# Masked heads: the value products of two heads alternate between two halves of one PSUM bank

**Profiler page.** One profiled execution on the slowest core, in us unless ns is written; L12 is line 12 of the kernel. 1 busy time (PEld: TensorE's weight loads), 2 busy tenths in 40 slices (PEclk: granted clock), 3 DMA queues, 4 the chain that ended last, 5 costly groups with the idle time before them and its releaser, 6 DMA issues.

```text
span 2898.6 us, 34682 instructions
## 1 busy us (share of the span) xinstructions
PE 2819.1 (97%) x13227; PEld 2305.5 (80%) x13227; DVE 1583.0 (55%) x2156; ACT 1119.7 (39%) x1535; POOL 38.8 (1%) x36
## 2 busy tenths in 40 slices
PE   9999999999999998999999999999999899999998
PEld 7987778888889777888887878888878568788886
DVE  5377745446535765554567655434563445644344
ACT  3145434334313652542342444322443544533222
POOL 2000000000200000000000000000000000000000
PEclk9999999999999999999999999999999999999999
DMA  4211223332332113333233323333332113233322
GB/s 154 90 56 44 78 82 100 88 101 82 107 90 65 50 59 87 87 98 101 85 105 107 109 69 102 91 109 89 99 88 60 30 44 111 72 94 93 108 77 83
DMA packets 468130, 249.91 MB, mean 86 GB/s; under 512 B 21222, under 2 KB 463551, under 8 KB 467903
## 3 DMA queue, kind: packets, MB, share of 16 engines
q1 hardware_dynamic: 468031, 248.54, 29.4%
HBM read 246.41 MB, written 2.10 MB: 86 GB/s over the span
## 4 chain that ended last, share of the span: by engine, by line
PE 90%; DVE 6%; ACT 2%; issue 1%; DMA 1%; DVEq 0%; SPq 0%; ACTq 0%
PE M L681 25%; PE M L683 25%; PE M L682 25%; DVE w_lo L1960 1%; PE M L754 1%; PE M L755 1%; PE M L756 1%; PE A L874 1%; PE A L811 1%; PE A L842 1%; PE A L886 1%; PE A L855 0%; PE A L827 0%; PE A L681 0%; PE A L1154 0%
## 5 line engine op out<-in xcount | busy, mean ns | idle before, releaser
L681 PE MATMUL M<-h_hi,w_hi 128*128 128x512 f32 x2280 | 898.4, 394 | 2.7 <-DVE w_lo L1960 2.3
L682 PE MATMUL M<-h_lo,w_hi 128*128 128x512 f32 x2280 | 889.5, 390 | 0.0
L683 PE MATMUL M<-h_hi,w_lo 128*128 128x512 f32 x2280 | 889.1, 390 | 0.0
L1389 ACT ACTIVATE w_hi<-stage 128x1024 fp32r<-128x1024 f32 (+4 forms) x512 | 500.5, 1020 | 740.4 <-PE M L683 660.3
L1960 DVE TENSOR_TENSOR w_lo<-stage,w_hi 128x1024 fp32r<-128x1024 f32 (+4 forms) x512 | 594.3, 1199 | 112.7 <-ACT w_hi L1389 112.0
L681 PEld LDWEIGHTS M<-h_hi,w_hi 128*128 128x128 f32 x2280 | 428.9, 188 | 98.2 <-issue 5.6
L682 PEld LDWEIGHTS M<-h_lo,w_hi 128*128 128x128 f32 x2280 | 429.0, 188 | 90.4 <-issue 2.6
L683 PEld LDWEIGHTS M<-h_hi,w_lo 128*128 128x128 f32 x2280 | 428.9, 188 | 90.5
L681 PE MATMUL M<-hid_hi,w_hi 128*128 128x512 f32 x704 | 274.6, 390 | 6.9 <-DVE hid_lo L2094 6.9
L682 PE MATMUL M<-hid_lo,w_hi 128*128 128x512 f32 x704 | 273.9, 389 | 0.0
L683 PE MATMUL M<-hid_hi,w_lo 128*128 128x512 f32 x704 | 273.9, 389 | 0.0
(11 more groups left out here) (438 smaller groups left out, 3324.6 us busy)
## 6 DMA issues: line engine op xcount, KB each, us to landing
stage<-in_w_up SPq DMA_DIRECT2D x88, 512.0 KB, 4.3
stage<-in_ffn_w_gate_up SPq DMA_DIRECT2D x88, 512.0 KB, 4.0
stage<-in_w_in SPq DMA_DIRECT2D x80, 512.0 KB, 4.2
stage<-in_w_down SPq DMA_DIRECT2D x32, 384.0 KB, 3.6
stage<-in_ffn_w_down SPq DMA_DIRECT2D x32, 384.0 KB, 3.6
stage<-in_od_w_in SPq DMA_DIRECT2D x21, 512.0 KB, 3.9
stage<-in_w_down SPq DMA_DIRECT2D x32, 320.0 KB, 3.5
stage<-in_ffn_w_down SPq DMA_DIRECT2D x32, 320.0 KB, 3.3
```

Source lines behind the costliest of these rows:

```text
L681: pe.matmul(bank, a_hi, b_hi, start=(n == 0), stop=False)
L682: pe.matmul(bank, a_hi, b_lo, start=False, stop=False)
L683: last = pe.matmul(bank, a_lo, b_hi, start=False, stop=(n == k - 1))
L1389: act.activation(w_hi[:, s, part * HALF:part * HALF + n], stage[:, part, 0:n], ACT.Copy)\
```

**Starting point.**

| what | value |
|---|---|
| time, median of 3 runs | 2900.18 us (2898.38 to 2900.63) |
| the profiled execution: time, span | 2900.38 us, 2898.6 us |
| busy share of the span: TensorE matmul, VectorE, ScalarE | 97%, 55%, 39% |
| chain that ended last, share of TensorE | 90% |
| value products of this loop (L1287), first start to last start | 2320.1 to 2384.8 us |
| granted TensorE clock, mean over the span | 0.989 |

**Task.**

```python
def attend_block(args):
    blk, qn, qr = args
    s = (jnp.einsum('bqhd,bkhd->bhqk', qn, k_nope)
         + jnp.einsum('bqhr,bkr->bhqk', qr, k_rope)).astype(jnp.float32) * scale
    q_idx = blk * Q_BLOCK + jnp.arange(Q_BLOCK)
    s = jnp.where(k_idx[None, :] <= q_idx[:, None], s, -jnp.inf)
    p = jax.nn.softmax(s, axis=-1).astype(v.dtype)
    return jnp.einsum('bhqk,bkhd->bqhd', p, v)
...
return jnp.concatenate([hm, ha], axis=-1) @ w_out
```

**Modification.** The value products of an even and the following odd head are issued together, after both heads' transposed tiles are back, alternating head by head for each key tile. Both write the third bank of the odd head, each its own 64 rows. The high and the low part are then taken once for the pair, over 128 rows. Scores of an even head now wait for the copies of the head two before at their start; scores of an odd head wait for the low part as before.

```diff
             def scores(h):
 
                 pe.wait_ge(rope_done, h + 1 if h < 4 else MLA_HEADS)
+                if h % 2 == 0 and h:
+                    pe.wait_ge(at_back, n0 + h - 1)
                 for i in (3, 2, 0, 1):
-                    if i == 1 and h >= 2:
+                    if i == 1 and h % 2 and h >= 2:
                         pe.wait_ge(at_out, n0 + h - 1)
...
-            def value(h):
+            def values(h):
 
                 pe.wait_ge(at_back, n0 + h + 1)
                 for kt in range(TT):
-                    last = pe.matmul(mla_banks(h)[2][mla_rows(h), kt * P:], v_h[:, kt, h * HD:(h + 1) * HD],
-                                     m_turned[:, h % 2, MLA_TURNED[kt]:MLA_TURNED[kt] + ST_N[kt]],
-                                     start=(kt == 0), stop=(kt == TT - 1))
-                last.then_inc(at_pv, 1)
+                    for g in (h - 1, h):
+                        last = pe.matmul(mla_banks(h)[2][mla_rows(g), kt * P:], v_h[:, kt, g * HD:(g + 1) * HD],
+                                         m_turned[:, g % 2, MLA_TURNED[kt]:MLA_TURNED[kt] + ST_N[kt]],
+                                         start=(kt == 0), stop=(kt == TT - 1))
+                last.then_inc(at_pv, 2)
...
             up_values(1)
-            value(0)
             for h in range(2, MLA_HEADS):
                 scores(h)
                 turn(h - 1)
...
-                value(h - 1)
+                if h % 2 == 0:
+                    values(h - 1)
             turn(MLA_HEADS - 1)
...
-            value(MLA_HEADS - 1)
+            values(MLA_HEADS - 1)
...
             def attended_hi(h):
 
                 act.wait_ge(at_pv, n0 + h + 1)
-                act.activation(h_hi[mla_rows(h), 4 + h // 2, :], mla_banks(h)[2][mla_rows(h), :], ACT.Copy).then_inc(at_hi, 1)
+                act.activation(h_hi[:, 4 + h // 2, :], mla_banks(h)[2][:, :], ACT.Copy).then_inc(at_hi, 2)
...
             def attended_lo(h):
 
                 dve.wait_ge(at_hi, n0 + h + 1)
-                dve.tensor_tensor(h_lo[mla_rows(h), 4 + h // 2, :], mla_banks(h)[2][mla_rows(h), :],
-                                  h_hi[mla_rows(h), 4 + h // 2, :].bitcast(F32), ALU.subtract).then_inc(at_out, 1)
+                dve.tensor_tensor(h_lo[:, 4 + h // 2, :], mla_banks(h)[2][:, :],
+                                  h_hi[:, 4 + h // 2, :].bitcast(F32), ALU.subtract).then_inc(at_out, 2)
```

More of the change, by code:

```diff
@@ L1939, in _ @@
             split_after(v0, 0)
-            attended_hi(0)
             for h in range(2, MLA_HEADS):
@@ L1945, in _ @@
                     split_after(v0 + 1, 1)
-                attended_hi(h - 1)
+                if h % 2 == 0:
+                    attended_hi(h - 1)
             back(MLA_HEADS - 1)
@@ L2754, in _ @@
             split_after(v0, 0)
-            attended_lo(0)
             for h in range(2, MLA_HEADS):
@@ L2760, in _ @@
                     split_after(v0 + 1, 1)
-                attended_lo(h - 1)
+                if h % 2 == 0:
+                    attended_lo(h - 1)
             attended_lo(MLA_HEADS - 1)
```

**Forecast.** The prediction took TensorE to set the time where the change acts. Its terms, 7.6 - 0.7 - 2.3 - 1.4 + 0.5 = 3.7 us saved, gave 2896.5 us, between 2893.8 and 2902.6 us.

**After the run.** Run time stayed within half a per cent, down by 0.27%.

The changed kernel took 2892.5 us against 2900.63 us, a ratio of 0.9973 with a 95% interval of 0.9963 to 0.9983. Timed a second time it took 2891.51 us against 2896.93 us, 0.9983 (0.9974 to 0.9992). The profiled execution took 2889.86 us, with a span of 2888.0 us and a mean granted clock of 0.991.

The account below looks back on a forecast made before the run.

Parts of the forecast that it names:

- a pair instead of two products, four times: Masked heads' value products: eight of 2.30 us, 18.4 us, become four overlapping pairs of about 2.7 us, 10.8 us; 7.6 us less.
- odd heads' transposes wait for the normalised probabilities: Odd heads' turns in the loop: without the value product in between, about 0.35 us of waiting appears, twice, 0.7 us lost.
- last transposes: the product moved from ahead of them only covered a wait: Before the last transposes: the 1.19 us wait becomes about 3.5 us, so 2.3 us of the saving are gone.
- slowed clock behind that longer wait: Behind the wait before the last transposes: slowed matmuls, as seen earlier after 3.48 us, cost about 1.4 us.
- first pair: shorter wait, and the clock kept: First pair: the 1.59 us wait on the odd head's low part hides some of the pair, 0.5 us back.
- Size of the overlap: Each pair: halves run beside each other, only the first pass alone, about 2.7 us; overlap given 7 in 10.
- The first pair: First pair of value products: the 1.59 us wait on the odd head's low part hides 0.5 us of it.
- The waits that take gain back: Odd heads' transposes in the loop: about 0.35 us of new waiting for normalised probabilities, twice, 0.7 us in all.
- The last pair: Before the last transposes: the product moves behind, wait grows to about 3.5 us, losing 2.3 us; slowed clock costs about 1.4 us.
- The strongest way to the other side: Halves take turns, last pair's 4.6 us lies open, new wait slows the clock: about 2903 us; slower by over 0.2%: 0.04.

**Why the prediction was right in direction and short in size.**

The main cause of the gain is that the two column halves of TensorE's array run beside each other. A pair of value products takes 2.37 us, as long as one product alone, so that four products of 2.30 us, 9.2 us, are gone. With both heads of a pair in the same half, and nothing else altered, a pair took 4.52 us and the kernel 2898.85 us, as long as before the change (ratio 1.0003). Between the second value projection and the output product behind the last value products, the change takes 67.96 us down to 61.82 us; both numbers came again in a second trace of each kernel (67.96 and 61.75 us).

Step by step, with what each forecast term measured in that stretch:

| step | forecast us | measured us |
|---|---|---|
| a pair instead of two products, four times | -7.6 | -9.2 |
| odd heads' transposes wait for the normalised probabilities | +0.7 | +0.7 |
| start of the scores of the fifth and seventh heads | not counted | +0.2 |
| last transposes: the product moved from ahead of them only covered a wait | +2.3 | +2.3 |
| slowed clock behind that longer wait | +1.4 | +1.6 |
| first pair: shorter wait, and the clock kept | -0.5 | -1.8 |
| sum | -3.7 | -6.2 (6.14 in the trace) |

The rows of the first pair: the third head's ten transposes, in the timeline of TensorE, and the clock by stretch (stretch and its length in us; busy us and instructions of TensorE, its weight loads, VectorE, ScalarE and GpSimd; granted clock; DMA share; GB/s). The kernel before:

```profile
2335.90 2.34 PE L1279 MATMUL A<-const,m_prob 128*128 128x128 f32 x10
...
2334.81:2339.79 4.98, 4.98 (x20) 4.28 (x20) 1.85 (x5) 1.51 (x5) 0.00 (x0) 0.66 0.63 181
```

The changed kernel, with the stretch behind the last long wait as the last line:

```profile
2329.31 1.25 PE L1281 MATMUL A<-const,m_prob 128*128 128x128 f32 x10
...
2324.42:2332.10 7.68, 6.07 (x34) 4.50 (x33) 5.93 (x12) 3.56 (x8) 0.00 (x0) 1.00 0.80 265
...
2364.58:2372.92 8.34, 8.34 (x35) 6.71 (x35) 0.00 (x0) 1.36 (x3) 0.00 (x0) 0.80 0.00 0
```

- **Size of the overlap: the step that failed most.** The forecast took a pair as one product and one pass of the other, 2.7 us, as if the first pass of one head had to run alone. But the matmuls of both heads start together from the first pass on, and the pair takes 2.30 us to the next work: 1.6 us missed.
- **The first pair: mis-sized by 1.3 us, and mostly for another reason.** The forecast had 0.5 us of the pair hidden in the wait for the second head's low part. That wait only fell from 1.59 to 1.46 us, 0.1 us. What the forecast did not see was the clock behind it: in the kernel before, TensorE then worked for some 3 us at a lowered clock. Over the 4.98 us that followed, the granted clock was 0.66 of 2.4 GHz, a mix of the two levels 1.2 and 2.4 GHz, and ten transposes took 2.34 us. After the change the granted clock there is 1.00 and the transposes take 1.25 us; that is 1.5 us, and the remaining 0.2 us lie ahead of the wait. It came so in both traces of each kernel, but why the clock fell behind the one wait and held behind the other stays open.
- **The waits that take gain back: right.** The even head's product no longer stands ahead of the odd head's transposes, and TensorE waits 0.17 to 0.18 us there, twice. From the start of the next even head's scores to the odd head's value product it took 5.86 to 5.87 us before and takes 6.23 to 6.24 us now, 0.37 us more each time. Scores of even heads now wait 0.15 to 0.17 us for the copies, where the value product of before also waited; from the transposes to them are 2.80 us in place of 2.71 us.
- **The last pair: right, and a loss inside the stretch.** The seventh head's product had covered the wait for the eighth head's probabilities. Moved behind, it leaves a wait of 3.62 us in place of 1.19 us; 2.3 us of the saving go there. With that product alone put back, the last transposes started at the same place (51.28 against 51.18 us into the stretch), and the stretch was 1.49 us shorter, since the clock stayed up. The kernel as a whole was not shown to be faster by it, at 2891.49 us against 2892.50 and 2891.51 us: in the one trace of it the clock fell to 0.78 over 7.9 us behind a later wait, where it stayed at 1.00 in the six other traces.
- **The strongest way to the other side** was that the halves take turns, with about 2903 us. Taking turns was what the run with both heads in one half did: 2898.85 us, no slower than before, with a stretch 0.65 us longer.
- **The median.** The change shortens its own stretch by 6.1 to 6.2 us; the two ratios stand for 7.8 and 4.9 us with intervals that both hold this. From 2900.2 us, 6.14 us less would be 2894.0 us, inside the stated range; what took the first timing 1.5 us further down to 2892.5 us the traces don't show. The rest of the program differs by 4.2 us between two traces of the same kernel, so the profiled spans' difference of 10.6 us is not the change's.

**What to carry to other kernels.**

When a matmul fills only 64 columns of the array, put two such products into different 64-row halves of the result and issue them alternately: here two then cost what one did. Alternate matmul by matmul; issued head by head the same pair took 3.93 us instead of 2.37 us. Before moving work to build such a pair, look at what it covered: the product that stood ahead of the last transposes only filled a wait, and its move gained nothing and cost 1.5 us by the clock within that stretch. Then look at the whole time too: with the product put back, the clock fell at a later wait and the kernel's time stayed the same within the noise.

**What the runs showed of the hardware that was not expected.**

- Two 64-column matmuls in different halves overlap fully in float32, both passes and all widths from 512 to 128: 2.37 us for sixteen records, against 4.52 us in one half.
- Matmuls for an idle half are taken ahead of earlier ones for the busy half. Issued head by head, the odd head's first 512-wide matmul ran while two 128-wide ones of the even head, issued before it, had not started. The Trainium skill, in "TensorE: Matmul & The Clock Gate", Part 3, The mechanism, has it that matmuls start and end strictly in program order; across the two halves this trace shows otherwise, and the measurement decides.
- The clock does not follow the length of the wait alone. Behind the wait for the second head's low part it fell in both traces of the kernel before, after 1.59 and 1.58 us (granted clock 0.66 and 0.65 over the 4.9 to 5.0 us that followed), and held at 1.00 after 1.46 us in both traces of the changed kernel and after 1.62 us in the run whose last two products were issued apart again. Behind the wait of 3.6 us ahead of the last transposes it fell in three traces (0.79 to 0.80 over 8.3 to 8.4 us) and held in one, that with the pairs issued head by head. Behind a later wait of 2.29 us for the low part of the weights it fell in one trace of seven, that same run's (0.78 over 7.9 us). What else decides was not tried.
